# Neighbourhood attention in units of two heads, with the value accumulators copied out before they are normalized

**Profile.** One profiled execution on the slowest core, in us unless ns is written; L12 is line 12 of the kernel. 1 busy time (PEld: TensorE's weight loads), 2 busy tenths in 40 slices (PEclk: granted clock), 3 DMA queues, 4 the chain that ended last, 5 costly groups with the idle time before them and its releaser, 6 DMA issues.

```text
span 3545.8 us, 47427 instructions; the slowest of 8 cores (3527.2 to 3545.8 us)
## 1 busy us (share of the span) xinstructions
PE 3164.2 (89%) x16352; PEld 1418.3 (40%) x16352; DVE 1938.4 (55%) x2639; ACT 1638.6 (46%) x2117; POOL 191.3 (5%) x248
## 2 busy tenths in 40 slices
PE   3787899999997889999899998999998776899998
PEld 1232344444454444444333333444443222344443
DVE  2788744444664744444666665444445898544445
ACT  3789631113543622114777775511126997512215
POOL 1010000000000000000011000000000000000000
PEclk8777999999996999999999998999999998999999
DMA  9451544543353344543344431354534113313222
GB/s 186 55 72 24 120 71 72 83 61 48 57 96 60 48 61 69 85 71 40 66 88 85 89 77 31 48 85 70 85 57 98 24 24 65 92 24 48 40 33 96
DMA packets 239945, 239.70 MB, mean 68 GB/s; under 512 B 42848, under 2 KB 195552, under 8 KB 239712
## 3 DMA queue, kind: packets, MB, share of 16 engines
q0 software_dynamic: 171840, 163.07, 32.9%
q1 hardware_dynamic: 67872, 73.59, 7.6%
HBM read 352.88 MB, written 33.69 MB: 109 GB/s over the span
## 4 chain that ended last, share of the span: by engine, by line
PE 76%; ACT 10%; issue 6%; DVE 4%; DMA 3%; SPq 1%; ACTq 0%; DVEq 0%; POOL 0%; POOLq 0%
PE ps L859 24%; PE ps L839 22%; PE ps L760 3%; PE ps L525 3%; PE ps L782 3%; PE ps L530 3%; PE ps L606 3%; PE ps L556 2%; PE ps L502 2%; PE ps L688 2%; ACT scr L1174 1%; PE ps L819 1%; DVE scr L1277 1%; PE ps L716 1%; ACT xT L1000 1%
## 5 line engine op out<-in xcount | busy, mean ns | idle before, releaser
L839 PE MATMUL ps<-h,wr 128*128 128x512 bf16 x4096 | 899.0, 379 | 38.7 <-ACT scr L1192 38.1
L859 PE MATMUL ps<-scr,wr 128*128 128x512 bf16 x4096 | 907.8, 379 | 0.0
L1192 ACT ACTIVATE scr<-ps 128x512 f32<-128x512 f32 x512 | 304.8, 596 | 1198.5 <-PE ps L839 1190.9
L1592 DVE TENSOR_TENSOR scr<-scr 128x512 bf16<-128x512 f32 x512 | 354.2, 693 | 564.1 <-ACT scr L1192 564.1
L1602 DVE SCALAR_TENSOR_TENSOR xT<-ps,mod,xT 128x512 f32<-128x512 f32 x512 | 384.1, 750 | 457.8 <-PE ps L859 457.7
L839 PEld LDWEIGHTS ps<-h,wr 128*128 128x128 bf16 x4096 | 396.6, 98 | 528.8 <-issue 60.2
L859 PEld LDWEIGHTS ps<-scr,wr 128*128 128x128 bf16 x4096 | 399.4, 98 | 479.0
L924 ACT ACTIVATE scr<-xT 128x512 bf16<-128x512 f32 x288 | 178.3, 625 | 231.4 <-DVE xT L1602 87.9
L1174 ACT ACTIVATE scr<-ps 128x1024 bf16<-128x1024 f32 (+3 forms) x256 | 218.7, 855 | 118.3 <-DVE ps L1560 66.4
L1560 DVE TENSOR_TENSOR ps<-ps,scr 128x128 f32<-128x128 f32 (+1 forms) x448 | 197.5, 493 | 131.3 <-PE ps L760 130.1
L951 ACT ACTIVATE h<-scr,mod 128x512 bf16<-128x512 f32 x240 | 192.3, 814 | 105.8 <-DVE scr L1277 104.7
(11 more groups left out here) (125 smaller groups left out, 2824.5 us busy)
## 6 DMA issues: line engine op xcount, KB each, us to landing
wr<-w_ff POOLq DMA_DIRECT2D x64, 1024.0 KB, 9.1
wr<-w_mod POOLq DMA_DIRECT2D x40, 1024.0 KB, 10.4
xT<-xin SPq DMA_DIRECT2D x48, 256.0 KB, 10.1
scr<-w_mod POOLq DMA_DIRECT2D x8, 1024.0 KB, 15.9
scr<-fbias POOLq DMA_DIRECT2D x16, 512.0 KB, 5.6
k_out<-wr SPq DMA_DIRECT2D x32, 256.0 KB, 2.6
v_out<-wr SPq DMA_DIRECT2D x32, 256.0 KB, 3.0
xd<-xT SPq DMA_DIRECT2D x32, 256.0 KB, 3.7
```

What stands on the lines that cost most here:

```text
L839: mm = pe.matmul(ps[:, (v - 1) % 3, :], w1[:, k, (c % 4) * 128:(c % 4 + 1) * 128], h[:, k, tb * TB:(tb + 1) * TB], start=(k == 0), stop=(k ...
L859: mm = pe.matmul(ps[:, 3 + (v - 1) % 3, :], w2[:, k % 4, oc * 128:(oc + 1) * 128], hid[:, k, tb * TB:(tb + 1) * TB], start=(k == 0), stop= ...
L1192: act.activation(out=rl[(v - 1) % 2], in_=ps[:, (v - 1) % 3, :], func=AF.Relu).then_inc(s_relu, 1)
L1592: dve.tensor_tensor(out=hid[:, c, tb * TB:(tb + 1) * TB], in0=r, in1=r, op=ALU.mult).then_inc(s_hid, 1)
```

**Starting point.**

| | before |
|---|---|
| median of 3 runs | 3540.21 us (3539.34 to 3544.82) |
| the profiled execution, its own time | 3547.33 us |
| its span on the slowest core | 3545.8 us (cores: 3527.2 to 3545.8) |
| TensorE matmul busy | 3164.2 us (89%) |
| VectorE busy | 1938.4 us (55%) |
| ScalarE busy | 1638.6 us (46%) |
| GpSimd busy | 191.3 us (5%) |
| mean granted clock of TensorE, slowest core | 0.948 |
| the chain that ended last, by engine | PE 76%, ACT 10%, issue 6%, DVE 4%, DMA 3% |
| first and last value product of the attention (start) | 1719.0 and 2169.6 us |

**Reference program.**

```python
for i in range(DEPTH):                      # 4 layers: RG-LRU, conformer convolution, attention, RG-LRU
    y = mixer(adaLN(rmsnorm(x)));  x = x + g1 * y
    x = x + g2 * (square(relu(adaLN(rmsnorm(x)) @ w1)) @ w2)      # d = 1024, d_ff = 4096

# the attention mixer (16 heads of 64), latent tokens: a window of 8 rows x 16 columns plus 256 context keys
s_loc = einsum('bqhd,brqchd->bhqrc', q_r, k_win) * ATT_SCALE + bias
s_ctx = einsum('bqhd,bkhd->bhqk', q_r, k_ctx) * ATT_SCALE
p = softmax(concatenate([s_loc, s_ctx]))
o = p_loc @ v_win + p_ctx @ v_ctx
y = o @ w_o                                 # context tokens: plain attention within each sequence
```

**Change tried.**

- A unit is now both heads at once: up to 512 columns of the first head in the first bank and the same columns of the second head in the next. A step has seven units instead of eight; each item gives two score products, one from partitions 0 to 63 and one from 64 to 127. One VectorE instruction adds the bias for both heads, and one ScalarE instruction takes the Exp of both.
- The values of a unit follow two units behind its scores instead of one. A step's first value products come after the piece of fill; in the other units the first head's come before it and the second head's behind it. The v product is cut into two pieces instead of four.
- VectorE copies each finished accumulator to SBUF (`pvs`, f32, in unused columns of two weight buffers). ScalarE makes the reciprocal from the copy, with the constant `DEN` folded into the Ln, and GpSimd multiplies copy and reciprocal into `oT`.
- The output product waits for `oT` by token block instead of for all of it. The loads of two weight tiles move: the second half of `w_o` is issued in step 30, and the first MLP tile after the last normalization.

```diff
 def att_units(i):
 
     r = 8 * i
-    ctx = [('ctx', 0, r, 8, 0), ('ctx', 1, r, 8, 512)]
+    ctx = [[('ctx', 0, r, 8, 0)], [('ctx', 1, r, 8, 0)]]
...
-    return [ctx,
-            [('E', 4 * i + 1, r, 8, 0), ('E', 4 * i + 2, r + 1, 7, 512), ('E', 4 * i + 5, r + 7, 1, 960)],
-            [('E', 4 * i, r, 6, 0), ('E', 4 * i - 2, r, 2, 384), ('E', 4 * i + 3, r + 3, 5, 512),
-             ('E', 4 * i + 4, r + 5, 3, 832)],
-            [('E', 4 * i - 1, r, 4, 0)]]
...
+    return ctx + [[('E', 4 * i + 1, r, 8, 0)],
+                  [('E', 4 * i + 2, r + 1, 7, 0), ('E', 4 * i + 5, r + 7, 1, 448)],
+                  [('E', 4 * i, r, 6, 0), ('E', 4 * i - 2, r, 2, 384)],
+                  [('E', 4 * i + 3, r + 3, 5, 0), ('E', 4 * i + 4, r + 5, 3, 320)],
+                  [('E', 4 * i - 1, r, 4, 0)]]
...
             def scores(gu):
 
-                s, u = gu // 8, gu % 8
-                c, i, hh, ui = s // 4, s % 4, u // 4, u % 4
+                s, u = gu // NU, gu % NU
+                c, i = s // 4, s % 4
                 b = 2 * (gu % 2)
-                p0 = 64 * hh
...
-                for kind, j, r, n, off in UNITS[i][ui]:
+                for kind, j, r, n, off in UNITS[i][u]:
...
-                    mm = pe.matmul(ps[:, b + off // 512, off % 512:off % 512 + n * 64], kl,
-                                   QT[s % 2][p0:p0 + 64, q0:q0 + n * 64], start=True, stop=True)
+                    for hh in range(2):
+                        p0 = 64 * hh
+                        mm = pe.matmul(ps[:, b + hh, off:off + n * 64], kl[p0:p0 + 64, j * 128:(j + 1) * 128],
+                                       QT[s % 2][p0:p0 + 64, q0:q0 + n * 64], start=True, stop=True)
                 mm.then_inc(s_S, 1)
...
-            def values(gu):
...
+            def values(gu, hh):
...
+                a = 2 * s + hh
                 w.wait_ge(s_exp, gu + 1)
-                if ui == 0 and s:
-                    w.wait_ge(s_on, 2 * (s - 1) + hh + 1)
-                elif ui == 0:
+                if u == 0 and a >= 2:
+                    w.wait_ge(s_pvc, a - 1)
+                elif u == 0:
...
-                    mm = pe.matmul(ps[:, 4 + hh, q0:q0 + n * 64], vl, PT[gu % 3][:, off:off + n * 64],
-                                   start=(ui == 0 and m == 0), stop=(ui == 3), skip_group_check=True)
+                    mm = pe.matmul(ps[:, pv_bank(a), q0:q0 + n * 64], vl,
+                                   PT[gu % 3][:, 512 * hh + off:512 * hh + off + n * 64],
+                                   start=(u == 0), stop=(u == NU - 1), skip_group_check=True)
                 mm.then_inc(s_pv, 1)
...
                 for s in range(NSTEP):
                     fill = fill_step(s)
-                    for u in range(8):
-                        scores(8 * s + u)
+                    for u in range(NU):
+                        gu = NU * s + u
+                        scores(gu)
+                        if gu >= 2 and u != 2:
+                            values(gu - 2, 0)
                         next(fill, None)
-                        if 8 * s + u:
-                            values(8 * s + u - 1)
-                values(8 * NSTEP - 1)
-                w.wait_ge(s_on, 2 * NSTEP)
+                        if gu >= 2 and u == 2:
+                            values(gu - 2, 0)
+                        if gu >= 2:
+                            values(gu - 2, 1)
+                for gu in range(NU * NSTEP - 2, NU * NSTEP):
+                    values(gu, 0)
+                    values(gu, 1)
                 for tb in range(NTB):
+                    w.wait_ge(s_on, 2 * (NSTEP - NTB + tb + 1))
                     for oc in range(NCH):
                         q = tb * NCH + oc
+                        if q == 1 or q == 2:
+                            w.wait_ge(s_pvc, 2 * NSTEP - 2 + q)
                         wo = wtile(('wo', 0, oc // 4))[:, 0:4096].rearrange("p (k n) -> p k n", k=8)
...
             def recip(s, hh):
...
-                w.wait_ge(s_pv, 8 * s + 4 * hh + 4)
                 i = 2 * s + hh
+                w.wait_ge(s_pvc, i + 1)
                 if i >= 2:
                     w.wait_ge(s_on, i - 1)
-                src = ps[64:128, 4, :] if hh == 0 else ps[0:64, 5, :]
+                src = pvs[0][64:128, :] if hh == 0 else pvs[1][0:64, :]
                 r = Rd[64 * hh:64 * hh + 64, :]
-                act.activation(out=r, in_=src, func=AF.Ln).then_inc(s_ln, 1)
+                act.activation(out=r, in_=src, func=AF.Ln, scale=1.0 / DEN).then_inc(s_ln, 1)
                 w.wait_ge(s_ln, i + 1)
                 act.activation(out=r, in_=r, func=AF.Exp, scale=-1.0).then_inc(s_R, 1)
...
-                for gu in range(8 * NSTEP):
-                    s, u = gu // 8, gu % 8
-                    if u == 0 and s and s + 1 < NSTEP:
-                        v_evict(s + 1)
-                    if u == 1 and s:
-                        recip(s - 1, 1)
-                    if u == 5:
-                        recip(s, 0)
-                    width = unit_width(UNITS[s % 4][u % 4])
-                    if u % 4:
+                for gu in range(NU * NSTEP):
+                    s, u = gu // NU, gu % NU
+                    width = unit_width(UNITS[s % 4][u])
+                    if u >= 2:
                         w.wait_ge(s_bias, n_bias(gu))
                     w.wait_ge(s_S, gu + 1)
                     if gu >= 3:
-                        w.wait_ge(s_pv, gu - 2)
+                        w.wait_ge(s_pv, 2 * (gu - 2))
                     b = 2 * (gu % 2)
-                    act.activation(out=PT[gu % 3][:, 0:width],
-                                   in_=ps[:, b:b + 2, :].rearrange("p a n -> p (a n)")[:, 0:width],
-                                   func=AF.Exp).then_inc(s_exp, 1)
-                    if u == 4 and s + 2 < NSTEP:
+                    act.activation(out=PT[gu % 3].rearrange("p (a n) -> p a n", a=2)[:, :, 0:width],
+                                   in_=ps[:, b:b + 2, 0:width], func=AF.Exp).then_inc(s_exp, 1)
+                    if u == 2 and s:
+                        recip(s - 1, 0)
+                    if u == 3 and s + 2 < NSTEP:
                         k_evict(s + 2)
+                    if u == 4 and s:
+                        recip(s - 1, 1)
+                    if u == 5 and s + 2 < NSTEP:
+                        v_evict(s + 2)
+                recip(NSTEP - 1, 0)
                 recip(NSTEP - 1, 1)
...
-            def divide(s, hh):
-
-                c, i = s // 4, s % 4
-                w.wait_ge(s_R, 2 * s + hh + 1)
-                p0 = 64 * hh
-                dve.scalar_tensor_tensor(out=oT[p0:p0 + 64, c, i * 512:(i + 1) * 512], in0=ps[p0:p0 + 64, 4 + hh, :],
-                                         scalar=DEN, in1=Rd[p0:p0 + 64, :], op0=ALU.mult,
-                                         op1=ALU.mult).then_inc(s_on, 1)
+            def pv_evict(s, hh):
+
+                i = 2 * s + hh
+                w.wait_ge(s_pv, 2 * NU * (s + 1) - 1 + hh)
+                if s:
+                    w.wait_ge(s_on, i - 1)
+                dve.tensor_copy(out=pvs[hh], in_=ps[:, pv_bank(i), :]).then_inc(s_pvc, 1)
...
-                    if ui:
-                        unit = UNITS[i][ui]
+                    if u == 2 and s:
+                        pv_evict(s - 1, 0)
+                        pv_evict(s - 1, 1)
+                    if u == 3 and s + 1 < NSTEP:
+                        q_evict(s + 1)
+                    if u >= 2:
+                        unit = UNITS[i][u]
...
-                            sc = ps[:, b + off // 512, off % 512:off % 512 + n]
-                            op = dve.tensor_tensor(out=sc, in0=sc, in1=bias_of(c, hh, item), op=ALU.add)
+                            sc = ps[:, b:b + 2, off:off + n]
+                            op = dve.tensor_tensor(out=sc, in0=sc, in1=bias_of(c, item), op=ALU.add)
                         op.then_inc(s_bias, 1)
-                    if u == 2 and s:
-                        divide(s - 1, 1)
-                    if u == 3 and s + 1 < NSTEP:
-                        q_evict(s + 1)
-                    if u == 5 and s + 2 < NSTEP:
+                    if u == 4 and s + 2 < NSTEP:
                         k_cast(s + 2)
-                    if u == 6:
-                        divide(s, 0)
-                divide(NSTEP - 1, 1)
+                pv_evict(NSTEP - 1, 0)
+                pv_evict(NSTEP - 1, 1)
...
+            def normalize(s, hh):
+
+                p0 = 64 * hh
+                w.wait_ge(s_R, 2 * s + hh + 1)
+                pool.tensor_tensor(out=oT[p0:p0 + 64, s // 4, s % 4 * 512:(s % 4 + 1) * 512], in0=pvs[hh][p0:p0 + 64, :],
+                                   in1=Rd[p0:p0 + 64, :], op=ALU.mult).then_inc(s_on, 1)
...
+            for s in range(NSTEP + 1):
+                c, i = s // 4, s % 4
...
+                if s:
+                    normalize(s - 1, 0)
+                    normalize(s - 1, 1)
...
+                if s == 30:
```

(102 more changed lines are left out.)

18 lines of the change are left out of this document (9 added, 9 removed).

**Estimate beforehand.** It took attention steps to be bound by ScalarE's 11.2 us plus a gap of about 1 us: 12.2 us, saving 67 us over 32 steps. With about 4 us at the stage's end, it predicted 3468 us, range 3436 to 3508.

**After the run.** Run time went down by 1.6%.

| | before | after |
|---|---|---|
| executions | 3539.34 to 3544.82 us (3) | 3485.42 and 3485.57 us |
| ratio | | 0.9842, 95% interval 0.9826 to 0.9859 |
| profiled execution: its time, span of the slowest core | 3547.33 us, 3545.8 us | 3485.42 us, 3483.1 us |
| attention, same core: first score product, first output product (start) | 1709.9, 2172.5 us | 1706.2, 2115.2 us |
| last q copy of VectorE to first output product | 27.0 us | 20.0 us |

The kernel became 1.6% faster, about 55 us. In some executions of these kernels the cores of one die ran at a lower granted clock and took some per cent longer; all times here, of the experiments too, are of the others. The attention stage is 53.6 us shorter on the profiled core, core 5 (462.6 to 409.0 us), so the gain lies there: 31 steps of 1.50 us, 46.5 us, and 7 us at the end of the stage.

What follows compares the result with a forecast made beforehand.

Steps and rivals of the forecast that it cites:

- The overlap of the heads: Attention score products: two 512-wide products on different row halves take 0.27 us instead of 0.54, about 1.5 us a step.
- these 2.6 us go almost whole: Attention step: TensorE's standstill at two Exps, about 2.6 us a step, nearly vanishes with value products two units behind.
- the 10.2 us that TensorE alone would need: Attention step on TensorE: 14.3 us less 2.6 of waits and 1.5 of overlapping score products.
- The limit by ScalarE and a gap: Attention step: ScalarE needs some 11.2 us, copies and first bias add open about 1 us of gap; 12.2 us taken.
- The step before: Attention before the change: 32 steps of 14.3 us each, from which the saving per step was reckoned.
- the forecast of 2.1 us for a step: Attention: each step falls from 14.3 to 12.2 us, 67 us over 32 steps.
- The end of the stage: End of attention, where the output product waited for the last division: gives about 4 us.
- The other side: Attention: heads don't overlap, two-buffer ring closes at 14.6 us a step, 3550 us; slower by over 0.2%: chance 0.04.

**Why the prediction was right, and where its sum was not.**

The prediction was 3468 us, with a range of 3436 to 3508 us; 3485.5 us was measured. The direction and the stage were right. The gain was 55 us where 72 were forecast.

**The main cause.** The kernel became faster because each attention step became shorter, 14.08 to 12.58 us on average, with TensorE busy 11.0 us a step instead of 13.0, and two parts of the change carry most of it. When the score products of both heads were made to use the same partitions again, so that they could not overlap, the kernel took 3513.05 us instead of 3485.5. When the value products went back to one unit behind their Exp, behind the fill, it took 3507.4 us. With both taken back it took 3529.6 us, which is 44 of the 55 us. The first two of these times are of a single execution each, the third the median of six. The remaining 11 us to the kernel before (0.5% by the ratio) belong to the rest of the change together.

**The overlap of the heads: right for TensorE, and not what the step gained.** The forecast was 0.54 us for a pair of 512-wide products falling to 0.27, worth 1.5 us a step. A pair fell from 0.54 to 0.32 us, so over 6.4 pairs TensorE was spared 1.4 us. The step gave back only 0.60 us of it (13.18 us without the overlap, 12.58 with it), because ScalarE sets the pace in more than half of the step: of a step of 12.48 us, 6.76 us pass on ScalarE from the first Exp with a bias to the Exp that frees the banks of the next step, and only the 5.72 us behind it run through TensorE, a copy and a bias add. In that kind of step the second part took 6.13 us without the overlap. The Trainium skill, "TensorE: Matmul & The Clock Gate", Part 3 on packing small matmuls, says that products in different tiles of the array run concurrently and start about 4 ns apart. The rows agree that they run at the same time: the two products of a pair took 0.60 us on the same half of the partitions and 0.39 us on opposite halves.

**The step that failed: "these 2.6 us go almost whole".** The prediction read two Exps of 1.03 us on the chain of waits of each step, with what lay around them, as time in which TensorE stands still. The same profile had TensorE busy 103.10 of 112 us, so that it stood still 1.1 us a step. During the first of the two Exps it was still working off fill that had been issued; the idle time at the value products behind them, in brackets, was

```profile
1906.79 0.60 PE L782 MATMUL ps<-scr 128*128 128x384 bf16 x4 [0.23 <-ACT scr L1174]
...
1912.12 0.59 PE L782 MATMUL ps<-scr 128*128 128x512 bf16 x3 [0.93 <-ACT scr L1174]
```

together 1.2 us and not 2.6; and two of the four kinds of step have only one such Exp on the chain. The chain tells whose work carried the time, not that another engine was idle. Nor did the waits go: TensorE is idle 13.9 of 112 us after the change. With the value products two units behind and partly ahead of the fill, the wait for an Exp moved from the value product (28.2 us in 224 us) to the score product (27.7 us) and kept its size. The new place of the value products was worth 0.46 us a step (13.04 to 12.58 us), 22 us in all; how much of it is distance and how much order stays open. In the kernel before, the greater distance alone, with reciprocals and divisions moved later, made it 1.1% slower. This error did not reach the forecast time: it went into the 10.2 us that TensorE alone would need (it is busy 11.0), and the 12.2 us of the forecast were built on ScalarE instead.

**The limit by ScalarE and a gap: right in form, and near the time by luck.** The forecast was 11.2 us of ScalarE and 1 us of gap, 12.2 us a step. ScalarE shows a full stretch of 8.66 us, one more Exp of 1.02 us, and waits of 0.58 and 2.22 us: 9.7 us of work and 2.8 us of waits. ScalarE's term was 1.5 us too large and the gap 1.8 us too small, and that the two errors nearly cancel is luck. The gap was taken as the delay by two copies and a bias add; in fact a path of its own ends there: TensorE's work behind the Exp that frees its banks (3.25 us), up to the last value product of the step before, then the second copy (0.61 us) and the bias add (1.22 us). Copies of 64 instead of 512 columns shortened the step by 0.30 us, leaving out half of the reciprocal by 0.75 us, each in its own part. So ScalarE and the gap do add up, as the sum had it, but with 6.8 us of ScalarE and 5.7 us behind it, while ScalarE does the rest of its work beside.

**The step before was taken too long.** 14.3 us is the longest of four kinds of step; they take, with few exceptions, 13.7 to 14.3 us, and all steps together 14.08 us on average. Over 32 steps the difference made some 7 us of the forecast. Together with 12.58 us instead of 12.2 us after the change, the forecast of 2.1 us for a step became 1.50.

**The end of the stage: 7 us instead of 4.** From the last q copy of VectorE to the output product it took 27.0 us before and 20.0 us after. This includes the shorter last step. TensorE has little fill left there, and the granted clock was 0.60 from 2140 to 2172 us before and 0.59 from 2100 to 2120 us after; two 512-wide score products, from their start to what follows, took 0.96 us before and 0.54 us after. With both parts of the change taken back the end took 24.5 us, so 4.5 of the 7 us are theirs. The other 2.5 us are as much as the output product had waited for the last division, a wait that is gone.

**The other side**, that the heads do not overlap and the ring of two score buffers closes only at 14.6 us a step, did not come: the pairs overlap, GpSimd's division takes 1259 ns with no engine waiting for it in the steps, and a mean step takes 12.58 us. Even without the overlap it took 13.18.

**What to carry to other kernels.**

Before an Exp or a copy on the chain of waits is counted as time of the matmul engine standing still, compare it with that engine's own idle time in the stretch: here 1.1 us a step stood against 2.6 read from the chain. Then see after the change whether the wait has gone or only moved to another instruction. Two products that contract over 64 rows, on opposite halves of the partitions, next to each other and writing different banks, took 0.6 of the time here (0.32 against 0.54 us), but the step gives back only what lies in the part of it where TensorE sets the pace. For a loop whose kinds of step differ, take the mean over a whole round of them. Where an engine is full for a stretch and waits behind it, look for the instruction at which the path leaves it: here 6.8 us of the 8.7 us that ScalarE was full were on the path, then 5.7 us of others, and each part responded to its own cut.

**What the runs showed of the hardware.**

- Two score products of 512 columns on opposite halves of the partitions took 0.39 us together, and 0.60 us on the same half; the products of 128 rows in the MLP kept their 379 ns.
- A wait of about a microsecond can cost more than itself: in the kernel before with value products two units behind, four products took 1.89 us instead of 1.04 us after waits of 0.65 and 1.11 us. Steps with such a fall had a mean granted clock of 0.90 and took 16.5 to 17.0 us, the others, at 1.00, mostly 14.8 to 15.1 us. In the changed kernel waits of 1.2 us recur in every step at a granted clock of 1.00, so the length of one wait alone doesn't tell it.
- GpSimd multiplied 64x512 f32 by 64x512 f32 in 1259 ns, where VectorE took 682 ns for the division from PSUM. The Trainium skill, "GPSIMD Engine Reference", section 4.1, says that GpSimd is about two times slower than VectorE in operations with two inputs; 1.85 times was seen, between operations that are not quite the same.
- One VectorE instruction over two banks took 1225 ns for 1024 columns, two of 512 columns took 2 x 696 ns: 167 ns less for the same columns.
